# Encoder block on eight cores: eight x buffers, parameter chains and chunk factors moved, skip weights loaded in the projection

**Profiler page.** One profiled execution on the slowest core, in us unless ns is written; L12 is line 12 of the kernel. 1 busy time (PEld: TensorE's weight loads), 2 busy tenths in 40 slices (PEclk: granted clock), 3 DMA queues, 4 the chain that ended last, 5 costly groups with the idle time before them and its releaser, 6 DMA issues.

```text
span 1033.6 us, 18402 instructions; the slowest of 8 cores (1024.6 to 1033.6 us)
## 1 busy us (share of the span) xinstructions
PE 827.4 (80%) x5894; PEld 449.7 (44%) x5894; DVE 746.6 (72%) x1281; ACT 549.7 (53%) x971; POOL 212.2 (21%) x226
## 2 busy tenths in 40 slices
PE   2769987345445456877876999999999999999996
PEld 1335543234434323333333555555555554444443
DVE  3797677799998548777774889999999997223323
ACT  5536654574764044677674766666666665211111
POOL 1112100120111031000000444454444444000000
PEclk9989998567777587889898999999999999999999
DMA  8676464406147854633331143444333342133233
GB/s 262 225 226 170 132 190 115 91 2 137 35 96 149 195 146 98 143 118 115 122 123 62 22 62 51 62 62 62 48 47 48 55 62 62 41 123 120 84 123 122
DMA packets 77261, 108.76 MB, mean 105 GB/s; under 512 B 14464, under 2 KB 54448, under 8 KB 77168
## 3 DMA queue, kind: packets, MB, share of 16 engines
q1 hardware_dynamic: 45008, 73.05, 25.3%
q0 software_dynamic: 31872, 34.48, 17.7%
q10 hardware_dynamic: 288, 0.06, 0.0%
HBM read 96.85 MB, written 29.66 MB: 122 GB/s over the span
## 4 chain that ended last, share of the span: by engine, by line
PE 63%; DVE 13%; ACT 9%; issue 8%; DMA 4%; SPq 1%; POOL 1%; DVEq 0%; ACTq 0%; POOLq 0%
PE wide L724 29%; PE wide L734 15%; PE wide L417 4%; DVE mm L753 3%; PE wide L676 3%; ACT PT L1217 2%; DMA wst<-w_in 2%; DVE x1t L759 2%; PE wide L431 2%; PE wide L570 2%; DVE mm L1031 2%; ACT h2b L1217 1%; PE psb L361 1%; PE wide L646 1%; ACT h2T L1217 1%
## 5 line engine op out<-in xcount | busy, mean ns | idle before, releaser
L724 PE MATMUL wide<-h2T,wub 128*128 128x412 bf16 (+1 forms) x1760 | 309.8, 339 | 1.6 <-ACT h2T L1217 1.6
L759 DVE SCALAR_TENSOR_TENSOR cv<-wide,cw,cv 128x410 f32<-128x410 f32 (+1 forms) x440 | 280.0, 644 | 34.8 <-ACT cv L1217 8.2
L724 PEld LDWEIGHTS wide<-h2T,wub 128*128 128x128 bf16 x1760 | 171.2, 97 | 140.1 <-issue 3.8
L1217 ACT ACTIVATE cv<-wide,cb,cw 128x410 f32<-128x410 f32 (+1 forms) x220 | 152.4, 693 | 110.7 <-PE wide L724 110.6
L734 PE MATMUL wide<-wdn,actT 128*128 128x512 bf16 x704 | 152.1, 379 | 1.5 <-DMA wdn<-w_down 1.5
L1634 POOL TENSOR_TENSOR actT<-cv,cv 128x410 bf16<-128x410 f32 (+1 forms) x110 | 116.0, 1055 | 174.3 <-ACT cv L1217 136.7
L734 PEld LDWEIGHTS wide<-wdn,actT 128*128 128x128 bf16 x704 | 68.8, 98 | 84.7 <-issue 1.9
L753 DVE TENSOR_TENSOR x<-wide,x1r 128x512 f32<-128x512 f32 x32 | 22.1, 692 | 96.3 <-DMA x1r<-x_scr 63.1
L1217 ACT ACTIVATE stat<-stat,epsc 128x1 f32<-128x1 f32 x16 | 4.7, 294 | 108.3 <-DVE stat L753 108.3
L417 PE MATMUL wide<-hT,w_in_bf 128*128 128x512 bf16 x224 | 57.1, 404 | 2.5 <-DVE hT L925 2.2
L1217 ACT ACTIVATE cv<-cv 128x410 f32<-128x410 f32 (+1 forms) x110 | 58.6, 533 | 0.0
(11 more groups left out here) (185 smaller groups left out, 1238.6 us busy)
## 6 DMA issues: line engine op xcount, KB each, us to landing
xt<-x SPq DMA_DIRECT2D x32, 512.0 KB, 9.5
wub<-w_up POOLq DMA_DIRECT2D x22, 512.0 KB, 9.8
xc<-x SPq DMA_DIRECT2D x17, 512.0 KB, 4.0
x_scr<-x1t POOLq DMA_DIRECT2D x17, 512.0 KB, 4.6
x1r<-x_scr SPq DMA_DIRECT2D x16, 512.0 KB, 3.6
y<-yo SPq DMA_DIRECT2D x32, 256.0 KB, 2.1
wdn<-w_down POOLq DMA_DIRECT2D x22, 256.0 KB, 3.7
wst<-w_in SPq DMA_DIRECT2D x8, 640.0 KB, 17.8
```

What stands on the lines that cost most here:

```text
L724: ins = pe.matmul(pf[:, 0:n + 2], wub[(p // 2) % 2 * 2 + gv][:, k, p % 2 * 128:p % 2 * 128 + 128], h2T[:, k, 1 + t0:3 + t0 + n], start=(k ...
L759: v.scalar_tensor_tensor(out=out, in0=a, scalar=s, in1=b, op0=op0, op1=op1).then_inc(dve_done, dve_up(*key))
L1217: a.activation(out=out, in_=in_, func=func, **how).then_inc(act_done, act_up(*key))
```

**Starting point.**

- time, median of 3: 1036.45 us
- profiled execution; span of its slowest core: 1035.43 us; 1033.6 us
- spans of the eight cores: 1024.6 to 1033.6 us
- TensorE busy: 827.4 us (80%)
- VectorE busy: 746.6 us (72%)
- ScalarE busy: 549.7 us (53%)
- GpSimd busy: 212.2 us (21%)
- DMA: 108.76 MB, mean 105 GB/s
- chain that ended last: PE 63%, DVE 13%, ACT 9%, issue 8%, DMA 4%

**Task.**

```python
def reference(x, ...):                       # x (4, 4096, 1024) float32, one layer
    h = rms_norm(x, norm_mix_g)
    proj = h @ w_in                          # 512 q, 128 k, 128 v, 512 u
    q, k = partial_rope(q, pos), partial_rope(k, pos)       # first 16 of 64 dims of a head
    attn = window_attention(q, k, v, sink)                  # 8 q heads, 2 kv heads, band of +-128
    ys = s5_bidirectional(u, a_re, a_im, log_step, b_re, b_im, c_re, c_im, d_skip)
    ys = gelu(ys); ys = ys * sigmoid(ys @ w_glu)
    x = x + concat(rms_norm(attn, norm_attn_g), rms_norm(ys, norm_ssm_g)) @ w_out
    h = rms_norm(x, norm_ffn_g)
    up = depthwise_conv(h @ w_up, conv_w, conv_b)           # width 3, 2 x 2816 channels
    x = x + (silu(gate) * val) @ w_down
    return rms_norm(x, norm_final_g)

def s5_bidirectional(...):                   # 32 groups of 16 channels, 64 complex states each
    step = exp(log_step); lam_bar = exp(lam * step)
    b_bar = ((lam_bar - 1.0) / lam)[..., None] * bmat
    y = d_skip * ug
    for direction, rev in ((0, False), (1, True)):
        bu = einsum('blgc,gpc->blgp', ug, b_bar[direction])
        states = associative_scan(a=lam_bar, bu, reverse=rev)
        y = y + real(einsum('gcp,blgp->blgc', cmat[direction], states))
    return y
```

**Patch.** The x buffers go from six to eight; the two new ones lie where the last of the four chunk-factor buffers (`Mc[3]`) is later written. `magnitude` and `transition` run ahead of the first scaling, and `powers` runs between the scaling of the `w_in` slices 3 and 5. The sixteen `to_states` parts, two in each of eight groups before, are now none in group 0, two in group 1, three in groups 2 and 3, and two in groups 4 to 7. The skip weights `dskc` have a place of their own and are loaded by GpSimd's queue during the projection instead of by SyncE's after it. Three memsets and the copy into `Ew` go from VectorE to GpSimd, where they stand ahead of the first `fraction`.

```diff
-NXT = 6
+NXT = 8
@@ prm_area
+    dskc = prm_area.alloc("dskc", [128, 32], F32)
@@ pj
-    xts = pj.pair("xt", [128, D], F32, NXT)
+    xts = pj.pair("xt", [128, D], F32, 6) + Area(nc, 43.5, 51.5).pair("xt_", [128, D], F32)
@@ sc
-    dskc = sc.alloc("dskc", [128, 32], F32)
@@ tensor_program, shifted
-                pe.wait_ge(dve_done, dve_at("Ew"))
+                pe.wait_ge(pool_done, pool_at("Ew"))
@@ vector_program
+        magnitude()
+        transition()
         norm_group(0)
         odd_transposed(0, 1)
         odd_transposed(0, 3)
         for kc in (1, 3, 5, 7):
             if kc == 5:
-                magnitude()
-            if kc == 7:
-                transition()
+                powers()
             v.wait_ge(wst_in[kc], 16)
             ts(w_in_bf[:, kc, :], wst[kc][:], gcol[:, 4 + kc:5 + kc], None, MUL, ALU.bypass, "w_in", kc)
         v.wait_ge(rmat_in, 16)
         v.tensor_copy(out=rmat[:], in_=rmat_f[:]).then_inc(dve_done, dve_up("rmat"))
-        powers()
...
+        units = iter([(c, d, ri) for c in range(4) for d in range(2) for ri in range(2)])
+
         for g in range(8):
+            n_parts = (0, 2, 3, 3, 2, 2, 2, 2)[g]
...
-            to_states(g // 2, g % 2, 0)
+            for _ in range(n_parts // 2):
+                to_states(*next(units))
             if 0 < g < 7:
                 odd_transposed(g + 1, 3 if g < NQKV_G else 1)
             if 0 < g < 7:
                 odd_transposed(g + 1, 1 if g < NQKV_G else 3)
-            to_states(g // 2, g % 2, 1)
+            for _ in range(n_parts - n_parts // 2):
+                to_states(*next(units))
...
         v.wait_ge(act_done, act_at("u", 7, 3))
-        v.memset(Pr[0][:, :, :, 0:1], 0.0).then_inc(dve_done, dve_up("Pr0"))
-        v.memset(skips[:], 0.0).then_inc(dve_done, dve_up("skips0"))
-        v.memset(Ew[:], 0.0).then_inc(dve_done, dve_up("Ew0"))
-        after("Ew0")
-        v.tensor_copy(out=Ew[:, 112:240], in_=ident[:]).then_inc(dve_done, dve_up("Ew"))
-        v.wait_ge(b_in, 96)
+        v.wait_ge(dsk_in, 32)
+        v.wait_ge(pool_done, pool_at("skips0"))
@@ gpsimd_program
             if gr == 0:
+                for e in range(2):
+                    g.dma_start(out=dskc[64 * e:64 * e + 16, :], in_=dsk_d[:, :]).then_inc(dsk_in, 16)
...
         g.wait_ge(pe_done, pe_at("u", 7, 3))
+        g.wait_ge(act_done, act_at("u", 7, 3))
+        g.memset(skips[:], 0.0).then_inc(pool_done, pool_up("skips0"))
+        g.memset(Ew[:], 0.0).then_inc(pool_done, pool_up("Ew0"))
+        g.memset(Pr[0][:, :, :, 0:1], 0.0).then_inc(pool_done, pool_up("Pr0"))
+        g.wait_ge(pool_done, pool_at("Ew0"))
+        g.tensor_copy(out=Ew[:, 112:240], in_=ident[:]).then_inc(pool_done, pool_up("Ew"))
         for c in range(4):
             fraction(c, 0)
             fraction(c, 1)
@@ sync_program
         s.wait_ge(pe_done, pe_at("u", 7, 3))
-        for e in range(2):
-            s.dma_start(out=dskc[64 * e:64 * e + 16, :], in_=dsk_d[:, :]).then_inc(b_in, 16)
         s.wait_ge(u_out, 16 * 8)
```

More of the change, by code:

```diff
@@ L308, in build_once @@
     b_in = semaphore("b_in")
+    dsk_in = semaphore("dsk_in")
     wst_in = [semaphore(f"wst_in{i}") for i in range(8)]
```

**Outcome.** The kernel now needs 1.4% less time.

The changed kernel took 1021.1 us (median of 4 runs, 1018.59 to 1023.12) beside 1036.2 us (1033.98 to 1036.75): 15.1 us less, ratio 0.9857 with a 95% interval of 0.9831 to 0.9883. The forecast was 1021.

A forecast was written before the change was run, and what follows sets the result against it. VectorE, not TensorE, was taken to bind the projection between 35 and 80 us, with VectorE idle at the hand-over; 10 + 6 = 16 us, from 1036.5 to about 1020.5 us; predicted 1021, range 1012 to 1030.

The forecast's parts named there:

- VectorE binds from 35 to 80 us, and groups 2 and 3 have room: Projection: VectorE busy 39.5 of 45 us, TensorE 29.5; from 80 to 120 us VectorE has 12 us free for 6.3 us.
- The first group's last products come 3 us earlier: Projection, group 0: with chains (about 7.5 us) in VectorE's wait for x and powers in its wait for weights, about 3 us.
- VectorE reaches the second scaling 6 us earlier, and group 2's scaling comes 11 us earlier, of which 10 are kept: Projection: chains and powers moved, two chunk-factor parts (6.3 us) out of group 0, eight x buffers; 10 us counted.
- The squares of group 2 no longer wait 3.18 us for x: Projection: eight x buffers remove this 3.18 us wait, part of group 2's scaling coming some 11 us earlier.
- At the hand-over 6.5 us earlier, 6 kept: Hand-over to chunk stage: VectorE's 5.65 us idle for skip weights goes, state factors start about 6.5 us earlier; 6 counted.
- The sum, 10 + 6: Projection 10 us plus hand-over 6 us give 16 us, from 1036.5 to about 1020.5; attention and feed-forward keep their lengths.
- The way to the other side: Groups 2 and 3 scalings delayed, TensorE at lower clock, ScalarE's late tables swallow hand-over gain: 1040 us; slower 0.03.

**Why the prediction was right, and where its steps were not.**

**The two causes.** The kernel fell from 1036.2 to 1021.1 us because VectorE's in-order list was shortened at the two places where the rest of the kernel waited for it, and the work put elsewhere met a full TensorE. Moving two of the sixteen chunk-factor parts out of group 0 is the largest piece: with two parts in every group again the scaling of group 2 came 6.5 us later behind that of group 1, and the cores whose mean granted clock was 0.90 or more ended 6.4 and 7.0 us later on average in two sets of runs (1022.3 and 1022.9 instead of 1015.9 us). The early skip weights, with memsets on GpSimd, are the other: put alone into the kernel before, they brought those cores from 1031.1 to 1024.4 us, 6.7 us. The parameter chains are worth 1.9 us, by the changed kernel with them back in their old places (1017.8 us), and the x buffers nothing: with six again the cores ended at 1015.8 us. The pieces add up to 15.0 to 15.6 us, and the same measure of the whole change gives 15.2 to 15.6; each piece is uncertain by about 0.7 us, so the sum agrees within its noise and no closer.

**"VectorE binds from 35 to 80 us, and groups 2 and 3 have room."** Right. On the slowest cores VectorE's busy time in that stretch fell from 39.5 to 29.2 us and TensorE's rose from 29.5 to 36.3. From 80 to 120 us VectorE rose from 28.2 to 34.3 of 40 us, and TensorE stayed busy for all of it. From the scaling of group 2 to that of group 7 the two kernels take 90.9 and 91.0 us.

**"The first group's last products come 3 us earlier."** This step failed: they came 0.9 us later (ScalarE's first copy of them started at 38.0 us instead of 37.1, mean of the cores). Both of its moves overfilled a wait. The magnitude and transition chains, sized at 7.5 us, went into VectorE's wait for the first x, which was 7.0 us long, and took 7.7 us there on the same core, so the first scaling began 1.5 us later (17.4 instead of 15.9). And with `powers` between the slices, slice 5 was scaled only at its end, and TensorE stopped for it, 3.0 us on four cores and 1.2 to 1.6 us on the other four; on the slowest core the matmuls behind the stop ran slower, four in 1.87 us where four had taken 1.03. The forecast had moved `powers` into a wait without asking who waits behind it: VectorE waited for slice 5 there, and TensorE for VectorE. The stop is the smaller part of the miss, 1.4 of 3.9 us. With `powers` behind the last slice instead, and the stop gone, the copy started at 36.6 us, only 0.5 us earlier than before the change; TensorE then worked from 26 to 35 us without a gap of 0.6 us, so the 3 us were not there to be had by moving `powers` alone. In that kernel the rotation waited behind `powers` instead, and the cores ended at the same 1015.9 us.

**"VectorE reaches the second scaling 6 us earlier, and group 2's scaling comes 11 us earlier, of which 10 are kept."** The mechanism was right, the size too high: 2.9 and 7.8 us. The chain of the projection was sized at 10 us and came out at 7.8 at the scaling of group 2. What was missing is at the front, with the first group's products (2.9 us instead of 6 at the second scaling); the 7.8 us were kept up to group 7, which is less than the 10 that were counted.

**"The squares of group 2 no longer wait 3.18 us for x."** True, but it was worth nothing: with six buffers in the changed kernel the wait was none to 2.37 us, and ScalarE's root of the mean square still started 1.2 us or more before VectorE came for it.

**"At the hand-over 6.5 us earlier, 6 kept."** Right in kind, a little low at the first state factor (7.6 us earlier) and close at the first scan (5.5) and the end (6.7, with this part alone). The forecast kept half a microsecond back for ScalarE's tables and copied weights; 2.1 us were taken. Before the change the skip weights' transfer ended last; after it GpSimd's fraction, ScalarE's tables and TensorE's chunk inputs do. ScalarE starts its copy of the weights 31.4 us after the scaling of group 7, where it was 30.9, while VectorE's state factors end at 36.0 us instead of 42.4. So VectorE now waits for TensorE on every core, 0.62 to 1.46 us. The other 1.1 us of the 2.1 is a product that took 2.35 us instead of 1.22 beside GpSimd's fraction, but without it the wait would only have been longer.

The sum, 10 + 6, landed within a microsecond in part by luck: the projection came out 2 us smaller, the hand-over no larger than counted at the first scan (5.5 us), and 2.1 us more lie between the first scan and the feed-forward stage, which the forecast had at nothing and whose cause was not isolated.

**The way to the other side**, three parts in groups 2 and 3 delaying the scalings there, did not happen: 19.9 us from the scaling of group 2 to that of group 3 in both kernels.

**What to carry to other kernels.**

Find the stretch in which an in-order engine is full while the engine behind it waits, and move what nobody needs yet out of exactly that stretch, into one where the other engine is full; its busy total need not fall. Before filling a wait, compare its length with the work (7.5 us did not fit into 7.0) and ask what stands behind the wait: work of 7 us put where VectorE waited for one weight slice held up that slice, and TensorE with it. A tiny load whose consumer is the next stage should be issued while the previous stage still runs: two transfers of 2 KB, issued late, cost more than 5 us.

**What was unexpected of the hardware.**

- VectorE and GpSimd slowed each other. The product of two SBUF tensors took 2.35 us instead of 1.22 when it ran beside GpSimd's `ang` subtraction, and that took 2.09 us instead of 1.32, which it had taken while VectorE stood idle. It shows in the changed kernel on every core, and with the hand-over part alone. Elsewhere it was there before the change too: two of VectorE's products (`Wc`) took 4.50 us beside a GpSimd subtraction, and 2.35 us where GpSimd stood idle. The Trainium skill, "SBUF — State Buffer", section "SBUF: two separate sides", has the two engines share one pair of ports under an exclusive lock, taken by a VectorE operation with two SBUF inputs against a GpSimd operation that reads SBUF; the trace agrees, with 1.1 us more on VectorE and 0.8 us more on GpSimd.
- With TensorE busy for 39.7 us or more of a 40 us stretch, the granted clock was 1.00 on cores 2 to 5 and 0.81 on cores 0, 1, 6 and 7 of one execution, and the latter did 217 to 223 matmuls where the former did 282 to 286. From the scaling of group 2 to that of group 7 it took them 103.0 us instead of 90.1 to 91.7. The four at 0.81 spanned 1036.6 to 1041.8 us, the other four 1020.4 to 1026.1: on average as much apart as the whole change gained. This was in a kernel like the changed one but with two chunk-factor parts in every group.
- On the slowest core a stop of TensorE of 3.04 us was followed by matmuls at nearly half speed (four in 1.87 us, then in 1.91 us), that is at about 1.2 instead of 2.4 GHz; its mean granted clock from 22 to 40 us was 0.81. The four cores of the changed kernel that stopped 3.0 us all ran the next four matmuls in 1.86 or 1.87 us; the four that stopped 1.2 to 1.6 us ran them in 1.02 us. Where TensorE slows down so, the time a stop costs is more than the stop.
